# Wide gate and up products in all feed-forward layers, with the last two PSUM banks first

### What is the reference?

```python
def swiglu(h, w_gu, w_down):                       # layers 0 to 3
    g, u = jnp.split(h @ w_gu, 2, axis=-1)
    return (jax.nn.silu(g) * u) @ w_down

def depthwise_conv_centred(z, w, b):
    S = z.shape[1]
    pad = CONV_W // 2
    zp = jnp.pad(z, ((0, 0), (pad, pad), (0, 0)))
    out = zp[:, 0:S] * w[0] + b
    for j in range(1, CONV_W):
        out = out + zp[:, j:j + S] * w[j]
    return out

def channel_sublayer(x, n2, w_gu, cw, cb, w_dn):   # layers 4 and 5
    h = rms_norm_2(x, n2)
    g, u = jnp.split(h @ w_gu, 2, axis=-1)
    g = depthwise_conv_centred(g, cw, cb)
    return x + (jax.nn.gelu(g, approximate=False) * u) @ w_dn
```

### Which lines change?

The loop of all six feed-forward parts now uses the wide form; before, only the first four did. The wide form writes banks 6 and 7 for the first tile of an iteration and 4 and 5 for the second, the other way round than before. The last two tiles, in the narrow form, go to banks 6 and 7 instead of 4 and 5. Two waits of TensorE for the scaling are gone, the one ahead of the loop and the one ahead of the last tile.

```diff
         def wide_half(q, a):
 
-            return banks[:, 4 + 2 * q:6 + 2 * q, a * S:(a + 1) * S]
+            return banks[:, 6 - 2 * q:8 - 2 * q, a * S:(a + 1) * S]
...
-                        w, o = w_split[:, (L["u"] + n) % 4, :, :], B[4 + n]
+                        w, o = w_split[:, (L["u"] + n) % 4, :, :], B[6 - 2 * q + g]
...
-                def gate_up(i, q, first=False):
+                def gate_up(i, q, first=False, bank=4):
                     for g in range(2):
-                        unit(L, 2 * q + g, i, B[4 + q][:, g * S:(g + 1) * S], h_split,
+                        unit(L, 2 * q + g, i, B[bank + q][:, g * S:(g + 1) * S], h_split,
...
                 down(0, 0, first=True)
-                repeated = wide_gate_up if L["idx"] < 4 else gate_up
-                if L["idx"] < 4:
-                    pe.wait_ge(s["gu_ready"], FT * f + 2)
                 with pe.Fori(1, FT // 2 - 1) as i:
-                    repeated(i, 0)
+                    wide_gate_up(i, 0)
                     down(i - 1, 1)
-                    repeated(i, 1)
+                    wide_gate_up(i, 1)
                     down(i, 0)
-                gate_up(FT // 2 - 1, 0)
-                pe.wait_ge(s["gu_ready"], FT * f + FT - 2)
-                gate_up(FT // 2 - 1, 1)
+                gate_up(FT // 2 - 1, 0, bank=6)
+                gate_up(FT // 2 - 1, 1, bank=6)
                 down(FT // 2 - 2, 1)
                 last_two()
...
                 with act.Fori(1, FT // 2 - 1) as i:
-                    tile_pair(i, False, L["idx"] < 4)
+                    tile_pair(i, False, True)
...
-                        gu, summed = work[:, 2 * q:2 * q + 2, :], B[4 + q][:, :].rearrange("p (a b) -> p a b", a=2)
+                        gu, summed = work[:, 2 * q:2 * q + 2, :], B[(6 if final else 4) + q][:, :].rearrange("p (a b) -> p a b", a=2)
...
-                with step.repeat(FT // 2 - 2, 4 if conv else 2, 1) as i:
-                    tile_pair(i, False, not conv)
+                with step.repeat(FT // 2 - 2, 6 if conv else 2, 1) as i:
+                    tile_pair(i, False, True)
```

### What did one profiled run look like?

How to read it: one execution, slowest core, us unless ns; L and a number is a source line. 1 busy time by engine, 2 the same in 40 slices (tenths; PEclk the granted TensorE clock), 3 DMA queues, 4 the chain that set the end, 5 groups by cost and what they waited for, 6 DMA issues and landing times.

```text
span 2227.9 us, 50652 instructions
## 1 busy us (share of the span) xinstructions
PE 2138.9 (96%) x20332; PEld 1997.5 (90%) x20332; DVE 1589.8 (71%) x2447; ACT 1252.0 (56%) x2142; POOL 36.5 (2%) x51
## 2 busy tenths in 40 slices
PE   6998999999999989899989989999999999999998
PEld 6887999999899989899989879999888999888998
DVE  7774666666666788666689646666877777877776
ACT  6855555555555557555468455545775445775443
POOL 0000000000000010000000000000100000100000
PEclk9999999999999999999999999999999999999999
DMA  5410555443545433465434105554434554434553
GB/s 212 152 31 22 180 186 192 150 143 124 188 171 196 152 105 124 131 200 189 160 106 150 31 23 189 190 197 154 131 114 152 192 194 157 128 114 161 180 190 110
DMA packets 88422, 326.99 MB, mean 147 GB/s; under 512 B 9808, under 2 KB 9936, under 8 KB 87632
## 3 DMA queue, kind: packets, MB, share of 16 engines
q1 hardware_dynamic: 87984, 322.72, 43.8%
q0 software_dynamic: 288, 2.10, 0.3%
HBM read 323.73 MB, written 1.05 MB: 146 GB/s over the span
## 4 chain that ended last, share of the span: by engine, by line
PE 80%; DVE 12%; ACT 6%; issue 2%; DMA 0%; SPq 0%; DVEq 0%; ACTq 0%
PE banks L2362 12%; PE banks L2342 8%; PE banks L2343 8%; PE banks L2344 8%; PE banks L2363 6%; PE banks L2375 5%; PE banks L2377 5%; PE banks L2376 5%; DVE w_split L2550 3%; ACT w_split L2441 2%; PE banks L1755 1%; PE banks L1757 1%; PE banks L1756 1%; DVE work L1190 1%; PE banks L1694 1%
## 5 line engine op out<-in xcount | busy, mean ns | idle before, releaser
L2550 DVE TENSOR_TENSOR w_split<-ring_a,w_split 128x1024 fp32r<-128x1024 f32 x474 | 567.8, 1224 | 168.7 <-ACT w_split L2441 167.0
L2342 PE MATMUL banks<-h_split,w_split 128*128 128x256 f32 x1992 | 579.8, 291 | 17.1 <-DVE h_split L2583 8.6
L2344 PE MATMUL banks<-h_split,w_split 128*128 128x256 f32 x1992 | 562.2, 282 | 0.0
L2343 PE MATMUL banks<-h_split,w_split 128*128 128x256 f32 x1992 | 561.9, 282 | 0.0
L2441 ACT ACTIVATE w_split<-ring_a 128x1024 fp32r<-128x1024 f32 x474 | 483.0, 1049 | 45.7 <-PE banks L787 20.3
L2362 PE MATMUL banks<-h_split,w_split 128*128 128x512 f32 x1152 | 409.2, 395 | 4.4 <-DVE work L2629 4.4
L2342 PEld LDWEIGHTS banks<-h_split,w_split 128*128 128x128 f32 x1992 | 376.8, 189 | 29.3 <-DVE h_split L2583 11.3
L2343 PEld LDWEIGHTS banks<-h_split,w_split 128*128 128x128 f32 x1992 | 375.9, 189 | 1.4
L2344 PEld LDWEIGHTS banks<-h_split,w_split 128*128 128x128 f32 x1992 | 374.5, 188 | 0.0
L2363 PE MATMUL banks<-h_split,w_split 128*128 128x256 f32 x1152 | 322.9, 280 | 0.0
L2375 PE MATMUL banks<-act_split,d_split 128*128 128x256 f32 x1008 | 285.0, 283 | 3.8 <-DVE act_last L2651 2.4
(11 more groups left out here) (301 smaller groups left out, 3394.3 us busy)
## 6 DMA issues: line engine op xcount, KB each, us to landing
ring_a<-wa SPq DMA_DIRECT2D x474, 512.0 KB, 4.1
ring_d<-wd SPq DMA_DIRECT2D x132, 512.0 KB, 4.4
tab_sb<-tab SPq DMA_DIRECT2D x1, 2448.0 KB, 13.6
hT<-na POOLq DMA_DIRECT2D x2, 1024.0 KB, 5.2
xT<-x SPq DMA_DIRECT2D x1, 1024.0 KB, 5.1
out<-xT SPq DMA_DIRECT2D x1, 1024.0 KB, 3.9
vec_sb<-vec SPq DMA_DIRECT2D x1, 288.0 KB, 5.1
tab_sb<-tab SPq DMA_DIRECT2D x1, 65.0 KB, 4.8
```

The costliest lines, as they stand in the source:

```text
L2342: mm(dst, w[:, 0, ks], x[:, 0, k, :], start=(k == 0), stop=False)
L2343: mm(dst, w[:, 0, ks], x[:, 1, k, :], start=False, stop=False)
L2344: last = mm(dst, w[:, 1, ks], x[:, 0, k, :], start=False, stop=(k == KT - 1))
L2550: v.tensor_tensor(w_split[:, u % 4, 1, :], ring_a[:, u % 4, :], w_split[:, u % 4, 0, :].bitcast(f32), ALU.subtract).then_inc(s["w_lo"], 1)
```

### How fast was the old version?

| what | value |
|---|---|
| time, median of 3 | 2232.71 us (2231.76 to 2233.43) |
| the profiled execution | 2230.33 us, its span 2227.9 us |
| granted TensorE clock, mean | 0.996 |
| PE busy | 2138.9 us (96%) |
| DVE (VectorE) busy | 1589.8 us (71%) |
| ACT (ScalarE) busy | 1252.0 us (56%) |
| chain that ended last, by engine | PE 80%, DVE 12%, ACT 6%, issue 2% |
| matmuls of the wide form (L2362) | 1152 |
| matmuls of the narrow form in units (L2342) | 1992 |

### What happened to the run time?

Change in run time: +0.77%.

| | before | after |
|---|---|---|
| time, median | 2233.07 us (2231.76 to 2235.9, 4 runs) | 2250.59 us (2247.82 to 2253.93, 4 runs) |
| the profiled execution, its span | 2230.33 us, 2227.9 us | 2253.93 us, 2251.9 us |

The ratio of after to before is 1.0077, with a 95% interval from 1.0064 to 1.009: 17.5 us lost, with 14 to 20 us inside the interval.

A forecast was written before the change was run, and what follows sets the result against it. The prediction took VectorE to become the limit in the convolution loops, at 9.11 us a half against TensorE's 8.50. It summed 2232.7 + 24 - 4 = 2252.7 us and forecast 2252 us, 8 times in 10 between 2245 and 2258.

The forecast's parts named there:

- One hidden tile takes 8.38 + 0.73 = 9.11 us: In the convolution loops, VectorE's 8.38 us half iteration plus 0.73 us for the addition makes 9.11 us, against TensorE's 8.50.
- Loss in the convolution parts: 11.9 us each, 24 us in all: In the two convolution layers, 18 halves each lose 0.66 us: 11.9 us a layer, 24 us in all.
- the end of each layer hardly change: At the end of each convolution layer, the time was expected to stay nearly the same; no size was given.
- Gain in the silu parts: 3 to 4.4 us: In four layers the first wide product stops waiting for scaling; of 4.4 us TensorE idle time, 3 to 4.4 comes back.
- ScalarE's copy fits into its idle time: In the wide form, ScalarE's added copy was expected to fit into time when ScalarE idles; no size was given.
- The strongest way to the other side, near 2224 us,: Convolution layers absorb the addition and gain 4.7 us beside the 4.4, ending near 2224 us; faster by over 0.2%: 0.05.
- The sum: For the whole kernel: 2232.7 us before, plus 24 us lost, minus 4 us gained, makes 2252.7 us.

### Why was the prediction right, and where it missed?

The main cause of the measured outcome is one VectorE instruction. In the two convolution parts VectorE and ScalarE already ran a closed chain, each waiting for the other, of 8.38 us for each hidden tile (in the first part 8.38 and 8.48 us by turns), while TensorE needed 8.63 us. The wide products bring an addition of gate and up on VectorE, and the next instruction starts 0.72 us after it; the chain grew to 9.12 us, and TensorE waits for it. With the addition alone put into the kernel before, the time rose by 22.6 us to 2254.75 us; with the addition alone left out of the changed kernel it fell by 25.4 us to 2225.24 us.

Point by point:

- *One hidden tile takes 8.38 + 0.73 = 9.11 us.* It measured 9.12 us in the last part and 9.12 and 9.20 us by turns in the other. The step that carried this was to read that the scaling started right behind the down-weight split with no wait for TensorE. It was the pace of VectorE with ScalarE, though TensorE was busy 96% of the time.
- *Loss in the convolution parts: 11.9 us each, 24 us in all.* Measured 12.4 and 12.9 us, 25.4 us in all. From the first to the last scaling the parts went from 174.1 to 186.3 and 185.6 us, 12.2 and 11.5 us more, which is the addition. The other 0.3 and 1.5 us came behind the last scaling. There TensorE waits 2.93 us for the last activations, and its clock drops to half afterwards. The prediction had the end of each layer hardly change; that step missed, by 1.5 us in the last part.
- *Gain in the silu parts: 3 to 4.4 us.* It was 5.2 us in the trace, and with the new bank order and the dropped waits alone the kernel took 2227.39 us, 4.8 us less than the kernel before. The prediction counted only the idle time of 1.1 us a part that the trace put down to the scaling, and took a little off. This is the wait in the first silu part of the kernel before:

```profile
263.36 0.28 PE L2377 MATMUL banks<-act_split,d_split 128*128 128x256 f32 x1
264.75 0.49 PE L2362 MATMUL banks<-h_split,w_split 128*128 128x512 f32 x1 [1.11 <-DVE work L2629]
265.08 0.28 PE L2363 MATMUL banks<-h_split,w_split 128*128 128x256 f32 x1
```

From the last matmul ahead of the wait to the first behind it that is 1.39 us where the changed kernel has 0.12, and the matmul behind the wait then took 0.49 us instead of 0.39. Together the wait cost 1.37 us, of which 1.11 us are counted as idle, and each part gained 1.2 to 1.4 us.

- *ScalarE's copy fits into its idle time.* It did: it ended 1.07 us before VectorE needed it.
- *The strongest way to the other side, near 2224 us,* took the addition to be absorbed and gave the wide products 0.13 us a tile in the convolution loops, 4.7 us. With the addition left out the time was 2225.24 us, close to that number, but not by the sum that it names: the convolution parts gained 0.9 us, not 4.7. The 4.7 us took 0.13 us, from TensorE's 8.63 to 8.50 us, for all 36 tiles of the loops. But before the change only about the last ten tiles of the two loops ran at TensorE's pace; nearly all the others already ran at the chain's 8.4 to 8.5 us, which shorter products don't change. With wide products and no addition the chain set the pace to the end, and the stretches from first to last scaling won 2.7 us. The lower clock behind the last scaling took 1.8 us of that back.
- *The sum.* 2252 us forecast, 2250.59 us measured. That it came so close is in part luck: the silu parts gained 1.2 us more than the 4 us in the sum and the convolution parts lost 1.4 us more than the 24, which cancels to 20.1 us of loss in the traces; the median times differ by 17.5 us.

The time of the addition could also be worked out from the Trainium skill. The page "VectorE: DVE Perf Modes", section "The TRN2 errata", gives for an fp32 tensor_tensor addition (N + 151)/0.96 ns, which makes an estimate of 691 ns at N = 512. The trace agrees: 689 ns on average over 108 additions, which read one operand from PSUM.

The Trainium skill's page "Perfetto Trace Analysis", section "Identifying the Most-Contended Engine", says to improve the engine with the highest occupancy first, and to judge TensorE by its weight loads, not by its matmuls. By that rule TensorE would be the target in the convolution parts, with weight loads for 85% of the time, and the trace disagrees. Here are the two parts in the changed kernel, as busy time of PE, PEld (the weight loads), DVE, ACT and POOL, then granted clock, DMA share and GB/s:

```profile
1688.09:1898.25 210.16, 196.96 (x1310) 177.77 (x1309) 163.07 (x239) 102.37 (x150) 0.00 (x0) 0.99 0.49 164
2037.42:2246.88 209.46, 196.85 (x1307) 177.49 (x1305) 158.10 (x232) 96.92 (x141) 0.00 (x0) 0.99 0.44 148
```

VectorE is busy for 75 to 78% of these stretches and ScalarE for under half, TensorE for 94% with matmuls. Neither VectorE nor ScalarE is full alone; together, one waiting about 0.5 us while the other takes its 0.42 us step on the tile, they set the pace.

### What carries over to other kernels?

Before a change gives TensorE less to do at the price of a VectorE step, look for the stretch where VectorE and ScalarE pass one tile through, and measure it from one instruction to the same one a tile later. If no idle time in it is put down to TensorE, an added instruction lengthens the loop by its full time (here 0.72 us for an addition of 0.69), however much TensorE is busy on average. In the silu layers, where VectorE waited 1.2 us a tile, the same addition stayed hidden and the tile took TensorE's 8.50 us; in the two layers with three more VectorE steps it added 23.6 us by the traces. With the narrow products kept in those layers, and the new bank order and the dropped waits everywhere, the kernel took 2227.39 us.

### What did the runs show of the hardware beside this?

TensorE's clock fell behind the longer wait at the end of the convolution parts. First the wait, by TensorE's timeline in the changed kernel, with matmuls from before and after the drop:

```profile
2239.27 0.38 PE L2375 MATMUL banks<-act_split,d_split 128*128 128x256 f32 x1 [2.93 <-DVE act_last L2647]
...
2239.73 0.28 PE L2375 MATMUL banks<-act_last,d_last 128*128 128x256 f32 x1
2239.84 0.28 PE L2376 MATMUL banks<-act_last,d_last 128*128 128x256 f32 x1
...
2240.63 0.42 PE L2375 MATMUL banks<-act_last,d_last 128*128 128x256 f32 x1
2240.84 0.41 PE L2376 MATMUL banks<-act_last,d_last 128*128 128x256 f32 x1
```

The start-to-start time rises from 0.12 to 0.21 us. The granted clock is the number behind the last pair of brackets:

```profile
2239.00:2240.00 1.00, 0.73 (x6) 0.73 (x7) 0.21 (x1) 0.00 (x0) 0.00 (x0) 1.00 0.00 0
...
2241.00:2242.00 1.00, 1.00 (x7) 1.00 (x6) 0.42 (x1) 0.00 (x0) 0.00 (x0) 0.50 0.00 0
...
2244.00:2245.00 1.00, 1.00 (x11) 1.00 (x10) 0.69 (x1) 0.00 (x0) 0.00 (x0) 1.00 0.00 0
```

So it went from 1.00 to 0.50, from 2.4 to 1.2 GHz, and was back at 1.00 by 2244. The last sum comes 11.65 us after the last scaling, against 10.17 us in the kernel before, where the same wait was 1.22 us and the clock stayed at 1.00. That is the 1.5 us. In part 4 the same fall cost 0.3 us only: there the last sum came 11.38 us after the last scaling even in the kernel before, 1.6 us behind the start of TensorE's last matmul (0.4 us in part 5), so that most of the lost time was spare.

Whether the fall costs anything depends on where it comes. With the addition alone in the kernel before, the clock fell behind an earlier wait, the one ahead of the last two tiles, and the last wait was short:

```profile
2229.45 0.36 PE L2342 MATMUL banks<-h_split,w_split 128*128 128x256 f32 x1 [1.97 <-DVE w_split L2550]
...
2231.00:2232.00 1.00, 1.00 (x7) 1.00 (x6) 1.00 (x2) 0.00 (x0) 0.00 (x0) 0.50 0.00 0
...
2241.19 0.39 PE L2375 MATMUL banks<-act_split,d_split 128*128 128x256 f32 x1 [1.38 <-DVE act_last L2654]
```

From 2229.45 to its last matmul ahead of the last wait TensorE took 10.08 us there; in the changed kernel the same matmuls, behind a wait of 1.89 us and with the clock at 1.00, took 8.62 us. TensorE had that time to spare, so the fall only shortened the next wait from 2.93 to 1.38 us; behind that one the clock stayed at 1.00, and the last sum came 10.17 us after the last scaling, just as in the kernel before. In the changed kernel, and with the addition left out of it, the fall came behind the last wait (2.93 and 1.97 us in part 5), where the last sums wait for TensorE. The two levels are those that the Trainium skill's page "TensorE: Matmul & The Clock Gate", in Part 1 on the clock gate, gives for the idle and the busy state.

The mixer between parts 2 and 3 took 237.4 us in the kernel before and 237.5 us with the addition alone, but 240.3 us in the changed kernel, 239.9 us with the banks alone and 240.0 us without the addition. The instructions are the same. One stretch of it shows a different clock, the kernel before first, then, in a fence of its own, the changed kernel:

```profile
1328.71:1338.71 10.00, 6.99 (x70) 6.31 (x67) 7.81 (x14) 6.74 (x12) 0.00 (x0) 1.00 0.03 5
```

```profile
1325.72:1335.72 10.00, 6.82 (x82) 6.04 (x78) 6.92 (x14) 6.83 (x13) 0.00 (x0) 0.83 0.03 12
```

Each of these is one execution, and the lower clock explains part of it at most, since the mixer fell behind from about 155 us into it. The three kernels with the new bank order show the same lower clock at the same place (0.83, 0.83 and 0.84), the two with the old order don't, which points to the change. The median times speak against it: with the banks and waits alone, the gain of 5.2 us in the silu parts less 2.5 us here would leave 2.7 us, while 4.8 us was measured with an interval from 2.9 to 7.1 us; for the changed kernel 20.1 us more in the feed-forward parts and 2.9 us here would make 23.0 us, while 17.5 us was measured with an interval from 14 to 20 us. The kernel before may have been profiled in an undisturbed execution: its mean granted clock was 0.996 there, and 0.991 to 0.995 in its 17 executions beside the experiments. So chance is the likelier reading, but it isn't settled.
